# Hybrid encoder trunk on eight cores: later values of a block's first pair, earlier merge weights, more output buffers

### What does this kernel compute?

```python
def token_mixer(h, ...):
    proj = h @ w_in
    ...
    ya = merge_heads(blocked_attention(qa, ka, va, A_HEAD_DIM ** -0.5))               # 8 heads of 64
    yb = merge_heads(blocked_attention(qb, kb, vb, (B_NOPE_DIM + B_ROPE_DIM) ** -0.5)) # 8 heads
    yc = merge_heads(rmsnorm(bidir_gla(qc, kc, vc, la_f, la_b), g_c_out)) * jax.nn.silu(c_g)
    gb = jax.nn.sigmoid(gates + b_gate).reshape(Bsz, T, N_BRANCH, D_MODEL)
    m = gb[:, :, 0] * (ya @ w_pa) + gb[:, :, 1] * (yb @ w_pb) + gb[:, :, 2] * (yc @ w_pc)
    return m @ w_out

def moe_ffn(h, w_router, w_e_gate, w_e_up, w_e_down):
    top_v, top_i = lax.top_k(logits, TOP_K)
    ...
    for e in range(N_EXPERTS):
        out = out + gate[..., e:e + 1] * swiglu(h, w_e_gate[e], w_e_up[e], w_e_down[e])
    return out

for i in range(DEPTH):
    x = x + token_mixer(rmsnorm(x, g_mix[i]), ...)
    x = x + (swiglu if i % 2 == 0 else moe_ffn)(rmsnorm(x, g_ffn[i]), ...)
return rmsnorm(x, g_final)
```

### What was edited?

Six parts: the values of a block's first beat are issued one beat later, together with those of its second beat; the merge's first three pieces of weights, and the output projection's weights, are loaded inside the mixers instead of after them; the output projection of layer 0 has eight residual tiles instead of four; the experts have eight result tiles `yst` instead of four; the wait at a down projection's second half asks for the first tile of each evicting engine only; and the next expert's first chunk waits for all but the last tile of VectorE, its second chunk for that one.

```diff
@@ lay_out
+    K.o_xr += [o(f"o_xr{i}", [128, D]) for i in range(4, 8)]
...
+    K.yst += [o(f"yst{i}", [128, 512]) for i in range(4, 8)]
@@ pe_mixers
         if t + 1 < BEATS:
             pe_scores(pe, K, l, t + 1)
-        if t:
+        if t >= 2 and t % 8 == 2:
+            pe_values(pe, K, l, t - 2)
+        if t and t % 8 != 1:
             pe_values(pe, K, l, t - 1)
@@ pe_expert
             if ex:
-                pe.wait_ge(s["e_evd"], 6 * ex)
+                pe.wait_ge(s["e_evd"], 6 * ex - 1)
                 pe.wait_ge(s["e_eva"], 4 * ex)
+        elif ch == 1 and ex:
+            pe.wait_ge(s["e_evd"], 6 * ex)
...
             elif half == 1 and q == 0:
-                pe.wait_ge(s["e_evd"], 6 * ex + 3)
-                pe.wait_ge(s["e_eva"], 4 * ex + 2)
+                pe.wait_ge(s["e_evd"], 6 * ex + 1)
+                pe.wait_ge(s["e_eva"], 4 * ex + 1)
@@ act_out
-            act_norm(act, K, 48, tt, K.o_xr[tt % 4][:], K.o_sq[tt % 2])
+            act_norm(act, K, 48, tt, K.o_xr[tt % 8][:], K.o_sq[tt % 2])
@@ act_experts (dve_experts and pool_results in the same way)
-                if k >= 4:
-                    act.wait_ge(s[f"yst{k % 4}"], 16 * (k // 4))
+                if k >= 8:
+                    act.wait_ge(s[f"yst{k % 8}"], 16 * (k // 8))
...
-                act.activation(out=K.yst[k % 4][:], in_=K.ps[(half * 5 + i) % 8], func=AF.Copy, scale=gate).then_inc(s["e_eva"], 1)
+                act.activation(out=K.yst[k % 8][:], in_=K.ps[(half * 5 + i) % 8], func=AF.Copy, scale=gate).then_inc(s["e_eva"], 1)
@@ pool_mixers
+        if t == BEATS - 12:
+            pool.wait_ge(s["a_fin"], (l + 1) * 20)
+            pool.dma_start(out=K.wo[:], in_=K.dr[f"wO{l}"]).then_inc(s["wo"], 16)
@@ pool_mixer_loads
+    if t == beat_of(NSTEP - 1, 2):
+        pool.wait_ge(s["c_sp"], (l + 1) * NSTEP)
+        pool.wait_ge(s["c_x"], (l + 1) * p.n_x)
+        for n in range(3):
+            pool_merge_piece(pool, K, l, n)
@@ pool_merge
-    pool.wait_ge(s["c_sp"], (l + 1) * NSTEP)
-    pool.wait_ge(s["c_x"], (l + 1) * p.n_x)
-    for n in range(3):
-        pool_merge_piece(pool, K, l, n)
-    pool.wait_ge(s["a_fin"], (l + 1) * 20)
-    pool.wait_ge(s["turn"], (l + 1) * p.n_turn)
-    pool.dma_start(out=K.wo[:], in_=K.dr[f"wO{l}"]).then_inc(s["wo"], 16)
@@ sp_out
-        for tt in range(4):
+        sp.wait_ge(s["y"], 32)
+        for tt in range(8):
             sp_residual_load(sp, K, "x", K.o_xr, tt, 16, 0)
...
-            if 1 <= tt and tt + 3 < NT:
-                sp_residual_load(sp, K, "x", K.o_xr, tt + 3, 16, 0)
+            if 2 <= tt < 10:
+                sp_residual_load(sp, K, "x", K.o_xr, tt + 6, 16, 0)
```

More of the change, by code:

```diff
@@ L321, in route_add @@
 def route_add(K, tt):
-    return (f"x{tt}", 176) if tt < 3 else (XQ[tt - 3][0], XQ[tt - 3][1] + 16)
+    return (f"x{tt}", 144) if tt < 3 else (XQ[tt - 3][0], XQ[tt - 3][1] + 16)
 class Chain:
@@ L369 @@
  wB1 wCg wqkv wgc wup0 wup1 wB2 wAkv wAq rope tabB qs0 qs1 qs2 wm0 wm1 wm2 wo wf0 wf1 wf2 wd rtc mts
- wgu0 wgu1 wgu2 wdn0 wdn1 wdn2 wdn3 wdn4 mtab0 mtab1 xs0 xs1 xs2 xs3 xs4 yst0 yst1 yst2 yst3 yt0 yt1 yt2 yt3 yo v_mt v_dma""".split()
-XQ = (("x3", 160), ("x4", 32), ("x5", 32), ("x6", 32), ("x7", 32), ("tabB", 32), ("rope", 640), ("xw0", 128), ("xw1", 128), ("xw2", 128), ("xw3", 128),
+ wgu0 wgu1 wgu2 wdn0 wdn1 wdn2 wdn3 wdn4 mtab0 mtab1 xs0 xs1 xs2 xs3 xs4 yst0 yst1 yst2 yst3 yst4 yst5 yst6 yst7 yt0 yt1 yt2 yt3 yo v_mt v_dma""".split()
+XQ = (("x3", 128), ("x4", 64), ("x5", 64), ("x6", 64), ("x7", 64), ("tabB", 32), ("rope", 640), ("xw0", 128), ("xw1", 128), ("xw2", 128), ("xw3", 128),
       ("qs0", 384), ("qs1", 320))
 H3 = (("qs2", 320), ("const", 80), ("mt0", 16))
-TAIL = (("x4", 48), ("x5", 48), ("x6", 48), ("x7", 48), ("xw0", 144), ("xw1", 144), ("xw2", 144), ("xw3", 144), ("tabB", 48), ("rope", 656),
+TAIL = (("x4", 80), ("x5", 80), ("x6", 80), ("x7", 80), ("xw0", 144), ("xw1", 144), ("xw2", 144), ("xw3", 144), ("tabB", 48), ("rope", 656),
         ("qs0", 400), ("qs1", 336), ("qs2", 416), ("const", 160), ("mt0", 96), ("rtc", 32), ("yt0", 0), ("yt1", 0), ("yt2", 0), ("yt3", 0))
@@ L571, in lay_out @@
     K.wdn += [o(f"wdn{i}", [128, 2048], BF16) for i in range(3, 5)]
+    K.yst += [o(f"yst{i}", [128, 512]) for i in range(4, 8)]
     WG = nc.sbuf_top // 64 * 64 - 8192
-    assert RT <= WG
+    assert max(o.at, RT) <= WG
     K.wgu.append(Room(nc, WG)("wgu2", [128, 4096], BF16))
@@ L1942, in dve_out @@
     for tt in range(NT):
-        dve.wait_ge(s[f"x{tt % 4}"], 32 + 16 * (tt // 4 + 1))
+        dve.wait_ge(s[f"x{tt % 8}"], 32 + 16 * (tt // 8 + 1))
         dve.wait_ge(s["o_mm"], tt + 1)
-        x = K.o_xr[tt % 4][:]
+        x = K.o_xr[tt % 8][:]
         dve_residual(dve, K, x, tt % 2 * 2, x)
@@ L1965, in dve_dense @@
             tt = 8 * hf + tl
-            dve.wait_ge(s[f"x{tt % 4}"], 96 + 16 * (tt // 4 + 1))
+            dve.wait_ge(s[f"x{tt % 4}"], 64 + 16 * (tt // 4 + 1))
             dve.wait_ge(s["o_mm"], 16 + tt + 1)
@@ L2134, in dve_experts @@
                 k = 10 * ex + 5 * half + i
-                if k >= 4:
-                    dve.wait_ge(s[f"yst{k % 4}"], 16 * (k // 4))
+                if k >= 8:
+                    dve.wait_ge(s[f"yst{k % 8}"], 16 * (k // 8))
                 gate = K.mtab[ex % 2][0:w, i, 2:3].bitcast(F32)
                 src = K.ps[(half * 5 + i) % 8][0:w, :]
-                dve.tensor_scalar(out=K.yst[k % 4][0:w, :], in0=src, scalar1=gate, scalar2=None, op0=ALU.mult).then_inc(s["e_evd"], 1)
+                dve.tensor_scalar(out=K.yst[k % 8][0:w, :], in0=src, scalar1=gate, scalar2=None, op0=ALU.mult).then_inc(s["e_evd"], 1)
             if half == 0 and ex == NEXP - 1:
@@ L2155, in dve_combine @@
     tt, half = divmod(k, 2)
-    dve.wait_ge(K.s[f"x{k % 4}"], 176 + 16 * (k // 4 + 1))
+    dve.wait_ge(K.s[f"x{k % 4}"], 144 + 16 * (k // 4 + 1))
     x = K.xres[:, tt, half * 512:half * 512 + 512]
@@ L2369, in pool_merge @@
 def pool_merge(pool, K, l):
-    s, p = K.s, K.p
-    pool.wait_ge(s["c_sp"], (l + 1) * NSTEP)
-    pool.wait_ge(s["c_x"], (l + 1) * p.n_x)
-    for n in range(3):
-        pool_merge_piece(pool, K, l, n)
-    pool.wait_ge(s["a_fin"], (l + 1) * 20)
-    pool.wait_ge(s["turn"], (l + 1) * p.n_turn)
-    pool.dma_start(out=K.wo[:], in_=K.dr[f"wO{l}"]).then_inc(s["wo"], 16)
+    s = K.s
     for j in range(8):
@@ L2486, in pool_results @@
         to = bass.IndirectOffsetOnAxis(ap=K.mtab[ex % 2][0:w, i, 1:2], axis=0)
-        pool.indirect_dma_start(out=K.dr[f"yt{half}"], out_offset=to, in_=K.yst[k % 4][0:w, :], in_offset=None).then_inc(s[f"yst{k % 4}"], 16)
+        pool.indirect_dma_start(out=K.dr[f"yt{half}"], out_offset=to, in_=K.yst[k % 8][0:w, :], in_offset=None).then_inc(s[f"yst{k % 8}"], 16)
 def pool_experts(pool, K):
@@ L2622, in sp_out @@
             sp.wait_ge(s["r_add"], tt + 1)
-            sp.dma_start(out=K.dr["x1"][tt_(tt), :], in_=K.o_xr[tt % 4][:]).then_inc(s[f"xw{tt % 4}"], 16)
-            if 1 <= tt and tt + 3 < NT:
-                sp_residual_load(sp, K, "x", K.o_xr, tt + 3, 16, 0)
+            sp.dma_start(out=K.dr["x1"][tt_(tt), :], in_=K.o_xr[tt % 8][:]).then_inc(s[f"xw{tt % 4}"], 16)
+            if 2 <= tt < 10:
+                sp_residual_load(sp, K, "x", K.o_xr, tt + 6, 16, 0)
 def sp_residual_load(sp, K, src, tiles, tt, hb, xw):
     s = K.s
[L2631 to L2634, removed]
+    ring = len(tiles)
+    if tt >= ring:
+        sp.wait_ge(s["hb"], hb + tt - ring + 1)
+        sp.wait_ge(s[f"xw{tt % 4}"], xw + 16 * ((tt - ring) // 4 + 1))
+    sp.dma_start(out=tiles[tt % ring][:], in_=K.dr[src][tt_(tt), :]).then_inc(s[f"x{tt % ring}"], 16)
 def sp_dense(sp, K):
@@ L2692, in sp_experts @@
         if ex >= 2:
-            for i in range(4):
-                sp.wait_ge(s[f"yst{i}"], yst_count(ex - 1, i))
+            for i in range(8):
+                sp.wait_ge(s[f"yst{i}"], yst_count(10 * (ex - 1), i))
         sp_lists(sp, K, ex)
@@ L2698, in sp_experts @@
         if k == 0:
-            for i in range(4):
-                sp.wait_ge(s[f"yst{i}"], yst_count(NEXP - 1, i))
+            for i in range(8):
+                sp.wait_ge(s[f"yst{i}"], yst_count(10 * (NEXP - 1), i))
         elif k >= 4:
@@ L2719, in sp_experts, with yst_count @@
     sp.wait_ge(s["yo"], 16 * NT)
-def yst_count(ex, i):
-    return 16 * len(range(i, 10 * ex, 4))
+def yst_count(n, i):
+    return 16 * len(range(i, n, 8))
 def sp_last_results(sp, K, half):
-    for i in range(4):
-        sp.wait_ge(K.s[f"yst{i}"], 16 * len(range(i, 10 * (NEXP - 1) + 5 * (half + 1), 4)))
+    for i in range(8):
+        sp.wait_ge(K.s[f"yst{i}"], yst_count(10 * (NEXP - 1) + 5 * (half + 1), i))
 def sp_overflow(sp, K):
```

### What did one profiled run look like?

One profiled execution on the slowest core, in us unless ns is written; L12 is line 12 of the kernel. 1 busy time (PEld: TensorE's weight loads), 2 busy tenths in 40 slices (PEclk: granted clock), 3 DMA queues, 4 the chain that ended last, 5 costly groups with the idle time before them and its releaser, 6 DMA issues.

```text
span 4961.0 us, 75129 instructions; the slowest of 8 cores (4852.5 to 4961.0 us)
## 1 busy us (share of the span) xinstructions
PE 4225.0 (85%) x25657; PEld 2229.0 (45%) x25657; DVE 1939.9 (39%) x3688; ACT 1942.6 (39%) x2847; POOL 892.2 (18%) x953
## 2 busy tenths in 40 slices
PE   6888888879899998888788789859888898897895
PEld 3444433324444443444433234437647556374571
DVE  4666666732322124666666622331112111011133
ACT  4667577742321124767677732211101111010112
POOL 1121222223200000112222223231111111111201
PEclk8999999999999999999999999979999999998997
DMA  4000110022454331000110032418767677585876
GB/s 116 13 4 16 30 32 27 22 64 39 103 150 111 77 85 30 8 4 16 35 34 24 23 64 39 122 40 150 133 125 140 133 131 133 104 144 109 158 169 196
DMA packets 116340, 391.01 MB, mean 79 GB/s; under 512 B 19168, under 2 KB 30816, under 8 KB 97760
## 3 DMA queue, kind: packets, MB, share of 16 engines
q0 software_dynamic: 65008, 275.09, 30.9%
q1 hardware_dynamic: 50928, 110.52, 6.7%
HBM read 576.85 MB, written 49.61 MB: 126 GB/s over the span
## 4 chain that ended last, share of the span: by engine, by line
PE 70%; DVE 9%; issue 7%; DMA 6%; ACT 5%; POOL 1%; SPq 0%; DVEq 0%; ACTq 0%; POOLq 0%; another core or an unknown queue 0%
PE ps L1223 15%; PE ps L1244 11%; PE ps L1015 7%; PE ps L1081 6%; PE ps L821 4%; PE ps L1029 3%; PE ps L1101 3%; PE ps L822 3%; ACT PT L1407 2%; PE ps L897 2%; PE ps L796 2%; DMA yt<-yst,mtab 2%; PE ps L786 2%; DVE num L1856 1%; PE ps L787 1%
## 5 line engine op out<-in xcount | busy, mean ns | idle before, releaser
L1407 ACT ACTIVATE PT<-ps 128x1024 bf16<-128x1024 f32 x1024 | 1012.4, 1025 | 260.2 <-PE ps L787 141.6
L1223 PE MATMUL ps<-xgT,wgu 128*128 128x256 bf16 (+1 forms) x7168 | 852.0, 283 | 109.4 <-issue 55.2
L1223 PEld LDWEIGHTS ps<-xgT,wgu 128*128 128x128 bf16 x7168 | 710.8, 99 | 251.2 <-issue 113.5
L1244 PE MATMUL ps<-wdn,aT 128*128 128x512 bf16 (+1 forms) x2072 | 529.9, 392 | 82.4 <-DVE yst L2139 72.1
L1567 ACT ACTIVATE sgf<-ps 128x304 f32<-128x304 f32 x448 | 166.1, 421 | 778.1 <-PE ps L1223 743.7
L2120 DVE TENSOR_TENSOR aT<-ps,sgf 128x304 bf16<-128x304 f32 x448 | 192.1, 470 | 696.9 <-PE ps L1223 678.8
L1015 PE MATMUL ps<-hT,wm 128*128 128x512 bf16 x1536 | 366.2, 382 | 26.1 <-DMA wm<-wM 26.1
L1244 PEld LDWEIGHTS ps<-wdn,aT 128*128 128x128 bf16 (+1 forms) x2072 | 182.9, 99 | 417.1 <-issue 283.1
L1081 PE MATMUL ps<-hT,wf 128*128 128x512 bf16 x1408 | 307.1, 381 | 4.0 <-ACT hT L1320 4.0
L1485 ACT ACTIVATE sg<-ps,vec 128x512 bf16<-128x512 f32 x192 | 131.9, 687 | 360.0 <-PE ps L1015 360.0
L821 PE MATMUL ps<-PT,Va 128*128 128x512 bf16 x512 | 202.5, 395 | 65.5 <-DVE num L1856 56.8
(11 more groups left out here) (265 smaller groups left out, 6397.7 us busy)
## 6 DMA issues: line engine op xcount, KB each, us to landing
wgu<-wE POOLq DMA_DIRECT2D x112, 1024.0 KB
wdn<-wEd POOLq DMA_DIRECT2D x112, 512.0 KB, 6.2
wf<-wF POOLq DMA_DIRECT2D x22, 1024.0 KB, 7.9
ropeA<-ropeA SPq DMA_DIRECT2D x40, 512.0 KB, 3.9
wm<-wM POOLq DMA_DIRECT2D x48, 384.0 KB, 4.9
o_xr<-x SPq DMA_DIRECT2D x19, 512.0 KB, 5.0
x_in<-x SPq DMA_DIRECT2D x16, 512.0 KB, 16.5
x<-o_xr SPq DMA_DIRECT2D x16, 512.0 KB, 3.7
```

The lines of the kernel that those rows point to most:

```text
L1223: ins = pe.matmul(ps[banks[2 * v + i]][:, 0:b - a], w[:, v, c, k, :], K.xgT[:, k, a:b], start=(k == 0), stop=(k == 7))
L1244: ins = pe.matmul(ps[(half * 5 + i) % 8][0:wd, :], K.aT[:, 4 * q + c, at:at + wd], w[:, c, :], start=(q == 0 and c == 0), stop=(q == 6 and ...
L1407: act.activation(out=K.PT[t % 3][:], in_=K.psall[:, b * 512:b * 512 + 1024], func=AF.Exp, scale=scale).then_inc(s["exp"], 1)
```

### How fast was the old version?

| what | value |
|---|---|
| time, median of 3 runs | 4948.46 us (4937.54 to 4950.21) |
| profiled execution: its time, span of its slowest core | 4962.57 us, 4961.0 us |
| spans of the eight cores | 4852.5 to 4961.0 us |
| TensorE matmul busy | 4225.0 us (85%), 25657 instructions |
| VectorE / ScalarE / GpSimd busy | 39% / 39% / 18% |
| L1407, ScalarE exponential 128x1024 | 1024 times, mean 1025 ns |
| L2139 / L1578, scaling of a result tile on VectorE / ScalarE | mean 746 / 684 ns |
| L1223, expert gate and up matmuls: busy, idle before them | 852.0 us, 109.4 us |
| L1244, expert down matmuls: busy, idle before them | 529.9 us, 82.4 us |

### What was predicted before the run?

The prediction took TensorE to bound the three stages the change acts in. Mixers 65, merge 24, experts 105 and output projection 6 sum to 200 off 4948, so 4748 us, with 4675 to 4825 in 8 of 10 cases.

### Faster or slower?

The kernel now needs 2.6% less time.

| | before | after |
|---|---|---|
| median time | 4949.34 us | 4828.39 us |
| ratio, 95% interval | | 0.9744 [0.9701, 0.9787] |
| profiled execution: time, span of its slowest core | 4962.57, 4961.0 us | 4824.8, 4823.2 us |
| TensorE matmul busy | 4225.0 us (85%) | 4209.0 us (87%) |
| mean granted TensorE clock, core 3 | 0.955 | 0.965 |

The change is faster by 2.6%, some 121 to 127 us of 4949. In some executions the cores of one die or of both show a lower granted clock and take longer, as here one of 5400.49 us (0.81 and 0.90 instead of 0.96), which the median still counts while ratios and readings of profiles leave such executions and cores out. The other three took 4817.54 to 4831.98 us, with a median of 4824.8. The prediction said 4748 us, so 200 saved, and 4675 to 4825: the result lies on the upper edge of that range.

What follows compares the result with a forecast made beforehand.

Steps and rivals of the forecast that it cites:

- Direction: Whole kernel: forecast faster with chance 0.95, within 0.3% 0.03, slower 0.02.
- The failed step: Mixers: delayed values find VectorE's accumulator copy nearly always done, so 65 of 106.5 us of TensorE waits are saved.
- the 40 us that were to come back: Mixers: part of the 106.5 us lost again, as exponentials three beats on need the probability buffer the delayed values free.
- The experts' sum: Experts: 135 us of TensorE's waits for evictions and stores saved, 30 given back, leaving 105.
- Late weights: Experts: stores overlapping the next expert's loads on busy DMA give back 30 us in waits for weights.
- The merge and the output projection: Merge: first weights loaded inside the mixers save 24 of 26.1 us; output projection: perhaps 6 us.

### Why was the prediction right in its direction and 80 us too hopeful?

**Direction: right.** The kernel became faster mainly because, in the experts, TensorE no longer waits for a result tile whose store has not landed. The experts took 1573.2 us before and 1465.8 after, 107.4 of the 137.8 us between the two profiled executions on the slowest core. Each expert's down projection runs in two halves; at the eight second halves TensorE waited 72.1 us before and 11.8 after. Eight tiles with the old wide waits brought these waits to 2.8 us a half, narrow waits with the old four tiles to 1.5, where they were 9: either cuts the store out. In the experts' stage eight tiles alone kept 74 of 97 us (mean of four cores) and narrow waits alone 80 of 96 (mean of eight), and in total time narrow waits alone gave a ratio of 0.9803, both together 0.9744.

**The failed step: "one beat later the copy is done, so the wait goes; 65 of its 106.5 us are kept."** The wait went (4.4 us left) and nothing was kept: apart from the merge's weights the mixers became 8.9 us longer. The step took the wait as a cost of the instruction that waited. It belongs to VectorE's queue, which runs in order: the copies of 0.69 us each stand ahead of the next state updates of the linear attention. Once TensorE no longer waits for the copies, it arrives earlier at a matmul that reads a state, and waits there for the same copies to get out of the way. The timeline of the changed kernel shows it (start us, us, engine and line, out<-in, [idle before <-releaser]):

```profile
268.55 0.38 PE L791 MATMUL ps<-qb,kh 128*128 128x512 bf16 x1
268.60 0.68 DVE L1862 COPY den<-ps 64x512 f32<-64x512 f32 x1 [1.28 <-PE ps L826]
...
269.30 0.69 DVE L1863 COPY num<-ps 64x512 f32<-64x512 f32 x1
270.03 0.35 DVE L1791 SCALAR_TENSOR_TENSOR Sbf<-Sst,dec,ps 128x128 bf16<-128x128 f32 x1
270.29 0.34 DVE L1792 SCALAR_TENSOR_TENSOR Sst<-Sst,dec,ps 128x128 f32<-128x128 f32 x1
...
270.52 0.19 PE L988 MATMUL ps<-qt,Sbf 128*128 128x64 bf16 x1 [1.59 <-DVE Sbf L1791]
```

The two copies run from 268.60 to 269.99, then the state update that L988 waits for; TensorE is idle for 1.59 us. Such waits sum to 80 us where there was under 1. The chip shows the cause from both sides. With the delay alone undone the waits for the copies are 106.9 us again, those for states under 1, TensorE's idle time in the two mixers is the same (300.5 us, 300.6 with the change), and the mixers are 7 us a layer shorter, since the granted clock was 0.50 for 20.5 us of each and not for 41.0 and 44.4. With the state updates moved ahead of the copies and the delay kept, the states' waits are 5 us and the mixers 892 us instead of 922. With that order but without the delay they take 913. So the delay alone loses, the order alone is worth little, and both together save 22 us a layer against neither, 44 in all on this core (36 as the mean over the eight). That is what the 106.5 us of waits were worth once their cause was gone, and not the 65 of the forecast: against the kernel without the delay 14 us of waits for the copies are left, and waits for exponentials (14 us), for the linear attention's keys (14) and for its decayed keys (15) are new.

**The reason given for the 40 us that were to come back: real, but small.** It was ScalarE's exponential, held by the delayed values. ScalarE does now wait for these values, but TensorE's waits for the exponentials, 60.7 us in the two mixers before, are 70.8 after, 10 us more and not 40. They stayed (73.4) when the states were moved ahead and the mixers became 29 us a layer shorter.

**The experts' sum: right (105 forecast, 107.4 measured), by the wrong parts.** The forecast took 135 us off the waits and gave 30 back to weights that come late. In fact the waits fell by 60.3 us at the second halves and only 20.0 between experts (84.9 to 64.9). The forecast had read the waits booked as `issue`, 43.8 us into three of the experts, as waits for a store; they are 41.3 us after the change. What stands there is mostly loading of TensorE's code. TensorE's program holds each expert's code three times, for three sizes, and branches to one; a jump out of one copy or over another costs about 3 to 6 us, and up to three follow one another. Where two or three jumps stand, the store had run beside them and its end brought only 3.1 us (56.8 to 53.7 us at four places); where one stands, it brought 16.9 (28.1 to 11.2 at three). With the three copies laid out in another order the gaps moved with the jumps: 4.8 and 16.3 us into the experts 1 and 2 became 18.0 and 2.8. The trace also has a queue for instructions, with packets of 16 KB: five of them lie in the gap of 16.3 us, one in that of 4.8. The Trainium skill, page "Runtime: NRT & Kernel Launch", section "Instruction fetch mechanics", says that a taken branch whose target is not yet in the engine's buffer stops the engine until the code has been fetched, with no price; the gaps agree with it and give one.

**What made up for that.** Late weights did not come: TensorE's waits for `wgu` in the experts went from 13.1 to 6.0 us on this core, and from a mean of 6 to one of 7 over the eight cores, so that the 7 us gained here are luck. And the matmuls themselves took 22 us less (852.0 to 847.1 and 529.9 to 513.1 us busy). After the wait of 8.25 us before a second half the granted clock was 0.50, the 1.2 GHz level, for the first 3.6 us and 9 matmuls; after the wait of 1.44 us that is left it stays at 1.00, and 17 matmuls fit. The first row is of before, the second of after (span, PE, PEld, DVE, ACT, POOL busy, granted clock, DMA share, GB/s):

```profile
3483.80:3487.40 3.60, 3.60 (x9) 1.30 (x10) 0.00 (x0) 0.00 (x0) 0.91 (x1) 0.50 0.18 55
```

```profile
3443.00:3446.60 3.60, 3.60 (x17) 1.62 (x18) 0.70 (x2) 0.00 (x0) 2.87 (x3) 1.00 1.09 192
```

So it is at every second half of all eight cores: 0.50 to 0.62 before, 1.00 after. 60.3 + 20.0 + 7.1 + 21.7 = 109.1, and 1.8 us of new waits inside the experts bring it to 107.3, the 107.4 but for rounding. As a mean over the eight cores the experts gained 96 us, so the close hit of 105 owes something to this core.

**The merge and the output projection: right.** The 26.1 us of waits for the first merge weights are gone (24 forecast). Each merge is 2 us shorter, since its first matmuls no longer run at the lower clock: it was 0.57 in the first 4.7 us of layer 0's merge before (first row) and 1.00 after.

```profile
1063.30:1068.00 4.70, 4.68 (x13) 1.78 (x14) 0.00 (x0) 1.02 (x1) 0.00 (x0) 0.57 1.15 171
```

```profile
1053.20:1058.00 4.80, 4.80 (x23) 2.11 (x23) 4.54 (x6) 2.13 (x3) 0.00 (x0) 1.00 0.01 3
```

The output projection gained 8.5 us (6 forecast). No run takes these parts back one by one, so whether its earlier weights or its eight residual tiles brought that is not shown.

**What stays open.** With eight tiles and the wide waits four cores were 29 us longer (medians) than with the whole change. 23 us lie in the experts, as 10.6 of waits at the second halves, 9 of longer matmuls, partly at the lower clock, and 3 of waits for weights; the rest is spread over stages that differ as much from run to run. Why the granted clock falls more often in the mixers with the delay is not shown either.

### What carries over to other kernels?

A wait that is named after one result of an in-order engine is a wait for that engine's queue: before its reader is moved later, see what stands behind that result in the queue and who reads it next, and move those up together with it. A wait that hides another one returns only the difference, so look for what else runs in its shadow; here it was code loading after a branch. A wait that the trace books without a releaser should not be counted to the nearest known cause. Where two remedies cut the same wait, price them together and not one by one.

### What was not expected of the hardware?

Between experts TensorE stood still for 3 to 5 us where one jump over code of this size lay (some of it for a tile), 10 to 13 for two and 14 to 18 for three in a row, and which of the copies comes last decides who pays. A wait of TensorE can cost more than its length: each of the 64 waits of 7.7 to 11.6 us at the second halves before the change was followed by 3.5 us at a granted clock of 0.50 to 0.62; behind waits of 2.8 us at the same place it was below 0.70 in 18 cases of 32, behind the 64 of 1.3 to 1.5 us after the change in none.
